# A hybrid attention/SSM block: the attention branch's first product ahead of the GLU, y moved in two halves, roots taken tile by tile

## What was changed

The unit list puts the first unit of the attention branch's weights ahead of the GLU's. PE takes the product "pa" of the first half of the columns right behind the SSM read-out; the GLU's product goes to banks 4 to 7 in place of 0 to 3, since "pa" now holds these. y moves to DRAM and back in two halves of 256 channels with semaphores of their own: the first half is stored behind read-out step 3 and loaded ahead of the copy of step 7. PE waits for each half by itself. In both residual norms each tile's root stands right behind its square (layer 0's second norm already had this).

```diff
-        rows(("glu", l), a["w_glu"][l], 0, 4, 0, 512)
         for nb in range(2):
             rows(("pa", l, nb), a["w_branch_attn"][l], 0, 4, nb * 512, 512)
+            if nb == 0:
+                rows(("glu", l), a["w_glu"][l], 0, 4, 0, 512)
             rows(("pb", l, nb), a["w_branch_ssm"][l], 0, 4, nb * 512, 512)
...
             def glu(l):
-                pe.wait_ge(ld_y, 16 * (l + 1))
                 for f in range(4):
+                    pe.wait_ge(ld_y[f // 2], 16 * (l + 1))
                     b = 6 + f % 2
...
-                    banks.begin(pe, key, f)
+                    banks.begin(pe, key, 4 + f)
...
+            def first_branch(l):
+                for t in toks(l):
+                    banks.released(pe, ("o", l, t))
+                branch(l, "pa", OT, 0)
+
+            def merge(l):
+                pe.wait_ge(s_ready, 4 * (l + 1))
+                branch(l, "pb", STR, 0)
+                branch(l, "pa", OT, 1)
+                branch(l, "pb", STR, 1)
                 pe.wait_ge(m_ready, 8 * (l + 1))
...
                 ssm_out(l)
+                first_branch(l)
                 glu(l)
                 merge(l)
...
+                def store_y(s):
+                    banks.released(act, ("y", l, 4 * s + 2))
+                    banks.released(act, ("y", l, 4 * s + 3))
+                    act.dma_start(yscr[l, c0:N, s * 256:(s + 1) * 256].rearrange("(c t) h -> c t h", t=T),
+                                  YY[s * 64:s * 64 + (64 if l == 0 else 32), :, :]).then_inc(y_stored[s], 16)
+
+                def load_y(s):
+                    act.wait_ge(y_stored[s], 16 * (l + 1))
+                    act.dma_start(YK[:, c0 // P:TT, s * 256:(s + 1) * 256],
+                                  yscr[l, c0:N, s * 256:(s + 1) * 256].rearrange("(t p) n -> p t n", p=P)).then_inc(ld_y[s], 16)
+
                 for q in range(10):
+                    if q == 9:
+                        load_y(0)
...
-                act.wait_ge(y_stored, 32 * (l + 1))
-                act.dma_start(YK[:, c0 // P:TT, :], yscr[l, c0:N, :].rearrange("(t p) n -> p t n", p=P)).then_inc(ld_y, 16)
+                        if p == 3:
+                            store_y(0)
+                store_y(1)
+                load_y(1)
...
                             square(l, "r0", toks(l), t, YA[:, t, :], JUNK)
-                            if t > toks(l)[0]:
-                                root(l, "r0", toks(l), t - 1)
-                root(l, "r0", toks(l), 3)
+                            root(l, "r0", toks(l), t)
...
                     square(l, "r1", toks(l), t, YA[:, t - 2 * l, :], JUNK)
-                    if l == 0:
-                        root(l, "r1", toks(l), t)
-                    elif t > toks(l)[0]:
-                        root(l, "r1", toks(l), t - 1)
-                if l == 1:
-                    root(l, "r1", toks(l), 3)
+                    root(l, "r1", toks(l), t)
```

More of the change, by code:

```diff
@@ L415, in build_program @@
         mi_loaded_late = [sem(f"mi_loaded_late{i}") for i in range(3)]
-        y_stored, ld_y, g_hi, g_ready = sem("y_stored"), sem("ld_y"), sem("g_hi"), sem("g_ready")
+        y_stored, ld_y = [sem(f"y_stored{s}") for s in range(2)], [sem(f"ld_y{s}") for s in range(2)]
+        g_hi, g_ready = sem("g_hi"), sem("g_ready")
         s_f, s_hi, s_ready = sem("s_f"), sem("s_hi"), sem("s_ready")
@@ L791, in glu @@
                     key = ("glu", l, f)
-                    banks.begin(pe, key, f)
+                    banks.begin(pe, key, 4 + f)
                     for k in range(4):
-                        ins = mm3(bank(f)[:, c0:N], lambda x, q: w[q][:, k, f * P:(f + 1) * P],
+                        ins = mm3(bank(4 + f)[:, c0:N], lambda x, q: w[q][:, k, f * P:(f + 1) * P],
                                   lambda x, q: GTR[:, x, k, c0:N], k == 0, k == 3)
@@ L799, in glu, with branch @@
                         banks.end_unit(ins, key, U[("glu", l)])
-            def merge(l):
+            def branch(l, name, src, nb):
                 c0 = 0 if l == 0 else CTX
+                w = unit((name, l, nb))
+                for f in range(4):
+                    key = (name, l, nb, f)
+                    b = f if name == "pa" else 4 + f
+                    banks.begin(pe, key, b)
+                    for k in range(4):
+                        ins = mm3(bank(b)[:, c0:N], lambda x, q: w[q][:, k, f * P:(f + 1) * P],
+                                  lambda x, q: src[:, x, k, c0:N], k == 0, k == 3)
+                    if f < 3:
+                        banks.end(ins, key)
+                    else:
+                        banks.end_unit(ins, key, U[(name, l, nb)])
+            def first_branch(l):
                 for t in toks(l):
                     banks.released(pe, ("o", l, t))
[L805 to L820, removed]
+                branch(l, "pa", OT, 0)
[4 more added lines that the diff above has]
+                branch(l, "pb", STR, 1)
                 pe.wait_ge(m_ready, 8 * (l + 1))
@@ L1290, in _ @@
                         act.wait_ge(s_f, 4 * l + f - 1)
-                    banks.release(nc.scalar.activation(SGT[:, f % 2, c0:N], banks_t[f][:, c0:N], ACT.Sigmoid,
+                    banks.release(nc.scalar.activation(SGT[:, f % 2, c0:N], banks_t[4 + f][:, c0:N], ACT.Sigmoid,
                                                        bias=CB[:, l, 80 + f:81 + f]), ("glu", l, f))
```

## The computation

```python
def _glu(y, w, b):
    g = jax.nn.gelu(y)
    return g * jax.nn.sigmoid(g @ w + b)

def _merge(o_attn, y_ssm, g_attn, g_ssm, w_pa, w_pb, w_o):
    m = jax.nn.sigmoid(g_attn) * (o_attn @ w_pa) + jax.nn.sigmoid(g_ssm) * (y_ssm @ w_pb)
    return m @ w_o
...
        s_l = _glu(y_l, w_glu[l], b_glu[l])
        m_l = _merge(o_l, s_l, ga_l, gb_l, w_branch_attn[l], w_branch_ssm[l], w_out[l])
        x = x + mod_l[2] * _rmsnorm(m_l, norm_g[l, 1])
```

## The kernel as it stood

| what | value |
|---|---|
| median of three runs | 2406.17 us (2405.96 to 2412.74) |
| profiled execution, its own time | 2407.22 us |
| span of the profile | 2405.4 us |
| PE busy | 2100.5 us (87%) |
| PE weight loads busy | 1694.9 us (70%) |
| VectorE busy | 1608.4 us (67%) |
| ScalarE busy | 1164.1 us (48%) |
| GpSimd busy | 339.5 us (14%) |
| granted TensorE clock, mean | 0.927 of full speed |

### One profiled run, no edit

How to read it: one execution, slowest core, us unless ns; L and a number is a source line. 1 busy time by engine, 2 the same in 40 slices (tenths; PEclk the granted TensorE clock), 3 DMA queues, 4 the chain that set the end, 5 groups by cost and what they waited for, 6 DMA issues and landing times.

```text
span 2405.4 us, 29478 instructions
## 1 busy us (share of the span) xinstructions
PE 2100.5 (87%) x10959; PEld 1694.9 (70%) x10959; DVE 1608.4 (67%) x1791; ACT 1164.1 (48%) x1155; POOL 339.5 (14%) x385
## 2 busy tenths in 40 slices
PE   4979966687999999689757679999999999999995
PEld 1757845575788888557646568888888888888884
DVE  2474275264445554655753479898989898989897
ACT  3223242234322222333413247777777777777775
POOL 2024941110200000023951110000000000000000
PEclk9979977798999999789968879999999999999998
DMA  8556301442722232257214559999999999999994
GB/s 271 193 198 223 118 5 19 123 150 95 238 96 98 95 105 88 88 181 256 73 17 133 184 186 395 379 383 371 384 364 390 371 385 363 389 370 384 366 384 149
DMA packets 248711, 544.76 MB, mean 226 GB/s; under 512 B 13896, under 2 KB 62880, under 8 KB 248480
## 3 DMA queue, kind: packets, MB, share of 16 engines
q1 hardware_dynamic: 226848, 485.59, 56.5%
q0 software_dynamic: 10224, 34.36, 5.0%
q10 hardware_dynamic: 11552, 23.64, 2.6%
HBM read 519.38 MB, written 27.30 MB: 227 GB/s over the span
## 4 chain that ended last, share of the span: by engine, by line
PE 44%; DVE 5%; POOL 4%; ACT 2%; DMA 2%; issue 2%; SPq 0%; ACTq 0%; POOLq 0%; DVEq 0%
PE bank L463 39%; POOL ssm_state L2206 1%; PE bank L920 1%; POOL scan_tmp L2201 1%; DVE split L1463 1%; POOL scan_tmp L2204 1%; POOL scan_tmp L2202 1%; ACT split L1036 1%; PE bank L495 1%; PE bank L725 1%; DMA raw<-in_w_mod 1%; DMA chunk_mats<-lag_blocks 0%; DMA sig_b<-gate_scratch 0%; ACT L1388 0%; SPq L2339 0%
## 5 line engine op out<-in xcount | busy, mean ns | idle before, releaser
L1463 DVE TENSOR_TENSOR split<-raw,split 128x2048 fp32r<-128x2048 f32 x221 | 512.4, 2328 | 306.8 <-ACT split L1036 304.5
L463 PE MATMUL bank<-split,block_in 128*128 128x512 f32 x2688 | 637.8, 393 | 4.5 <-DVE block_in L1468 2.3
L463 PEld LDWEIGHTS bank<-split,block_in 128*128 128x128 f32 x2688 | 498.1, 188 | 114.7 <-DVE split L1463 10.1
L1036 ACT ACTIVATE split<-raw 128x2048 fp32r<-128x2048 f32 x221 | 422.4, 1915 | 206.7 <-PE bank L463 198.9
L463 PE MATMUL bank<-HT,split 128*128 128x512 f32 (+1 forms) x1824 | 379.5, 370 | 2.9 <-DVE HT L1468 2.9
L463 PEld LDWEIGHTS bank<-HT,split 128*128 128x128 f32 x1824 | 319.7, 191 | 60.1 <-DVE HT L1468 3.3
L463 PE MATMUL bank<-split,block_hidden 128*128 128x512 f32 x1344 | 314.9, 390 | 0.0
L463 PEld LDWEIGHTS bank<-split,block_hidden 128*128 128x128 f32 x1344 | 251.3, 188 | 52.6 <-DVE split L1463 0.2
L463 PE MATMUL bank<-split,HT 128*128 128x512 f32 (+1 forms) x816 | 178.4, 381 | 29.3 <-DVE HT L1468 24.4
L463 PEld LDWEIGHTS bank<-split,HT 128*128 128x128 f32 x816 | 146.9, 200 | 62.9 <-DVE HT L1468 25.4
L2294 POOL DMA_INDIRECT token_out<-block_out_rows,dest x4 | 4.9, 1224 | 948.5 <-ACTq L1427 947.6
(11 more groups left out here) (345 smaller groups left out, 2313.2 us busy)
## 6 DMA issues: line engine op xcount, KB each, us to landing
raw<-in_w_exp_up SPq DMA_DIRECT2D x56, 1024.0 KB, 7.5
raw<-in_w_mod SPq DMA_DIRECT2D x48, 1024.0 KB, 7.2
raw<-in_w_exp_down SPq DMA_DIRECT2D x48, 1024.0 KB, 6.8
raw<-in_w_exp_gate SPq DMA_DIRECT2D x40, 1024.0 KB, 7.2
raw<-in_w_in SPq DMA_DIRECT2D x26, 1024.0 KB, 5.1
exp_small<-in_w_exp_gate SPq DMA_DIRECT2D x24, 1024.0 KB, 7.0
exp_tok<-in_w_exp_gate SPq DMA_DIRECT2D x24, 1024.0 KB, 7.1
exp_x<-in_w_exp_up SPq DMA_DIRECT2D x24, 1024.0 KB, 7.0
```

The lines of the kernel that those rows point to most:

```text
L463: ins = nc.tensor.matmul(outp, lhs(x, w), rhs(x, w), start=start and j == 0, stop=stop and j == 2)
L1036: nc.scalar.activation(split[:, slot, 0, :], src, ACT.Copy).then_inc(w_round, 1)
L1463: V_.tensor_tensor(split[:, slot, 1, :], src, split[:, slot, 0, :].bitcast(F), ALU.subtract).then_inc(w_split, 1)
```

## Expected

Around the GLU the prediction saw nothing at its peak, with PE idle for y's trip through DRAM. Gains of 7 + 4 + 5 + 1 = 17 us gave 2389 us, range 2381 to 2398 us.

## Measured

New time over old: 0.9931, so faster.

The kernel takes 2389.57 us, the median of six runs (2381.18 to 2400.01), against 2406.07 us for six runs of the kernel before (2400.25 to 2412.74). The ratio is 0.9931, with a 95% interval of 0.9902 to 0.9959. The profiled execution has a span of 2388.8 us against 2405.4 us: 16.6 us less, at nearly the same amount of work.

What follows compares the result with a forecast made beforehand.

Steps and rivals of the forecast that it cites:

- The new order fills the wait for y: Attention branch's product, 11.04 and 5.92 us, needs nothing of y and moves into PE's idle 14.21 and 8.73 us.
- Layer 0, the SSM product 8.4 us earlier, less perhaps 2 us of clock: SSM product starts at 485.5 instead of about 493.9 us; slower clock after the gap; counted as 7 us.
- The tail of the GLU: Layer 0, before the SSM product: the GLU output's last low part, formerly hidden, lands 5.7 us behind the GLU's end.
- Layer 1, 4.2 us: 2 us counted ahead of the GLU; behind it 5.92 us become 3.74 us; counted as 4 us.
- The merge moves with its start: Behind layer 1's SSM product: the merge, fed by gate loads, moves with that product's start; no size of its own.
- The roots, 2.5 us in each layer and under 1 us at the end: Residual norms: the last-but-one tile's residual, 2.53 us, runs under the last tile's product; counted as 5 and 1 us.
- The named risk: Read-out: early half of y delays small transfers, 2 us at each of four steps; with splits near 2413 us; slower 0.02.
- two weight splits ahead of the sigmoids: Other part of the risk: two weight splits instead of one ahead of the sigmoids, 4 us per layer.
- The sum: Whole kernel: 7 + 4 + 5 + 1 = 17 us gained, all on the path.

## Looking back

### Why the prediction came out right, and where its reasons were off

The time forecast was 2389 us, and 2389.57 us was measured, against 2406.07 us before. The main cause of the gain is that PE waits less for y between the SSM read-out and the first product of the SSM branch: from the read-out's end to the end of that product the two layers together took 11.4 us less. From the attention's last copy to the last tile of the output projection, a longer stretch around it, they took 15.1 us less. Two parts of the change share this: the attention product moved ahead, run alone, shortened the longer stretch by 7.5 us, and y moved in halves, run alone, by 6.0 us; the two together without the roots by 13.7 us. The roots, run alone, shortened the three norm tails by 5.7 us.

- **The new order fills the wait for y: held, but it is not the larger part there.** PE's idle time ahead of the transposes went from 14.21 to 0 us in layer 0 and from 8.73 to 0.83 us in layer 1. The prediction named the product's move as the mechanism and took the halves as what lets y be back in time. From the read-out's end to the end of the first SSM product the order alone gained 5.7 us, the halves alone 9.2 us without any product moved, and the two together 10.0 us, so they overlap: one fills the wait that the other shortens. With y in one piece PE still waited 1.53 us behind the moved product in layer 0. On the longer stretch the two come out as a sum because the halves alone lost 3.6 us in the read-out, which the two together did not, and because the kernels with the new order were 1.9 to 4.0 us shorter behind the SSM product, where the other kernels lie within 0.6 us; no run takes this last gain apart, and the prediction did not have it.
- **Layer 0, the SSM product 8.4 us earlier, less perhaps 2 us of clock.** That makes 6.4 us, but 7 us were counted in the sum. Counted from the read-out's end the product started 10.4 us earlier (35.3 against 45.8 us) and ended 7.8 us earlier. The tail of the GLU came into the open as forecast, 5.60 us where 5.7 us were expected. What was undersized is the way there: with PE busy instead of idle ahead of the transposes, their stretch to the GLU took 6.2 us in place of 7.5 us at a granted clock of 0.96 in place of 0.50, and the GLU's product 12.55 us in place of 13.32 us at 0.88 in place of 0.83. The clock then took back 2.6 us: the SSM product needed 13.64 us in place of 11.04 us behind the new gap. It had a granted clock of 1.00, the level of 2.4 GHz, when it followed another product without a gap; behind 5.6 us of idle time it has 0.80, so part of it ran at the level of 1.2 GHz. The Trainium skill's page "TensorE: Matmul & The Clock Gate" says in Part 1 that "the default state is throttled, and activity releases the throttle". The trace agrees in the direction: the products behind idle time are the slow ones.
- **Layer 1, 4.2 us: 2 us of it ahead of the GLU.** The GLU started 3.1 us earlier and the SSM product 5.1 us earlier, but the prediction left out the clock here, which took back 1.5 us (7.41 in place of 5.92 us): 3.6 us at the product's end. The two errors nearly cancel.
- **The merge moves with its start: held.** PE's wait for the merged sum ahead of the output projection stayed at 7.3 us in layer 0 and went from 14.2 to 13.9 us in layer 1.
- **The roots, 2.5 us in each layer and under 1 us at the end: held.** Measured 2.5, 2.3 and 0.85 us, in the whole change and with the roots alone. In layer 1 tile 2's residual is not quite done when tile 3 is ready: VectorE turns to tile 3 at 1365.87, and tile 3's square was over at 1365.38. The next stage's first matmuls came earlier by 2.5 and 2.3 us. In layer 0 only 1.4 to 1.8 us of that are left at its second norm. In the times the roots are not seen on top of the rest: without them the order and the halves took 2389.83 us.
- **The named risk, the early half of y in the way of the read-out's small transfers: real, but not in the whole change.** The prediction placed these transfers on ScalarE's queue; the traces show SyncE and GpSimd issuing them, so ScalarE's queue is not what they share with y. With the halves alone the read-out in layer 0 took 67.3 and 66.8 us in two profiles against 63.8 us before, and 63.3 us with the first half loaded late. In the whole change it took 63.0 us. There the new order of the weight list leaves one weight load of 1 MB beside the early half, not two, and the last step waited 1.3 us and not 3.7 us. That the weight load makes this difference was seen in each trace, but not tried by itself. The other half of the risk, two weight splits ahead of the sigmoids, cost nothing that shows: the two splits (3.70 us) do stand there, but in layer 0 the first sigmoid still waited 0.54 us for PE, and in layer 1 the last one 0.91 us.
- **The sum.** 17 us were forecast as 7 and 4 for the two layers, 5 for the roots and 1 at the end. Measured in their own stretches these are 7.8, 3.6, 4.8 and 0.85 us, again 17 us. Not in the forecast are 3.7 us more ahead of and behind these stretches, between the attention's last copy and the output projection's last tile, and 4.1 us lost in stretches that the change doesn't touch: that the two nearly cancel is luck. Six runs give 16.5 us between the medians, and the interval reaches from 10 to 24 us, so the times could not tell 17 us from 13 or 21 us.

### What to carry to other kernels

When an engine waits for a round trip, ask two questions apart: can something else be put into the wait, and can the trip be made shorter. Here the one, alone, gained 5.7 us between the read-out and the end of the first product behind the GLU and the other 9.2 us, but both together 10.0 us: they work on the same wait, and the first to act leaves the second less to gain. Work that is moved into a gap leaves a gap where it stood: read what it was hiding there, and what clock the product behind the new gap will get. And where runs of one kernel scatter by more than a part of the change is worth, compare the stretch between two fixed points of the traces, kernel by kernel, before the spans. Cut it in pieces as well: two gains that seem to add over a long stretch can overlap in the piece that they are about, with something else making up the sum.

### What the runs showed of the hardware

Half of the bytes didn't take half of the time. The load of y took 5.2 us for 1 MB and 3.6 us for 512 KB in layer 0, 4.0 us for 512 KB and 2.7 us for 256 KB in layer 1. The issues after, in the two windows of the trips (size each, median us to landing), layer 0 first:

```profile
y_scratch<-y_chunks ACTq DMA_DIRECT2D x1, 512.0 KB, 6.3
y_tok<-y_scratch ACTq DMA_DIRECT2D x1, 512.0 KB, 3.6
...
y_scratch<-y_chunks ACTq DMA_DIRECT2D x1, 256.0 KB, 3.8
y_tok<-y_scratch ACTq DMA_DIRECT2D x1, 256.0 KB, 2.7
```

A straight line through each pair, two points only, leaves an estimated 2.0 and 1.4 us for no bytes at all. The Trainium skill's page "DMA: Bandwidth & Descriptors" gives about 2.0 us as the part of a transfer that doesn't scale with its size, in "Anatomy of one DMA" (for transfers that GpSimd issues); the loads here, issued by ScalarE, lie near it.

What else is under way counts for more than this. The same load of 512 KB in layer 0 took 3.6 us for the second half, behind the weight loads, but for the first half 9.8 us beside one weight load of 1 MB (whole change) and 11.1 us beside two (halves alone).

The store shows no gain that can be put down to its size: 512 KB by itself took 6.3 us to land in layer 0, where each of two took 6.9 us before, but with the order alone each of two took 5.2 us; in layer 1 256 KB took 3.8 us against 3.2 us. What splitting by itself saves on the store these runs do not show.
